# Modulation rows computed on TensorE, waits carried by the instructions, GpSimd's state copy moved ahead of a halo add, and one PSUM copy moved from ScalarE to VectorE

## What was changed

Four things change. (1) The 8 modulation blocks are made on TensorE alone: for each of 8 chunks of 128 input channels and each of 4 quarters of a block, one float32 product with one column of `silu(c)` as weights, summed in PSUM; VectorE's sums are gone, and the product stands one tile earlier and behind the transposes of the next tile. (2) On ScalarE, VectorE and GpSimd, the last wait ahead of an instruction is carried by the instruction instead of being an instruction of its own, in some 70 places of the code. (3) In the third step GpSimd copies the backward state ahead of the add of the halo columns. (4) The transposes of k are copied by VectorE at the end of the third step, not by ScalarE at the start of the fourth.

```diff
 # TensorE
                 def mod(n):
-                    h.wait_ge(dve_mac, 8 * n + 8)
+                    h.wait_ge(wst_in, 16 * (n + 1))
                     h.wait_ge(dve_b6, USE6["m", n])
...
-                    for j in range(4):
-                        mm = h.matmul(banks[6][32 * j:32 * j + 1, 0:128], ones[:, 0:1], macc[:, j * 128:(j + 1) * 128], start=True, stop=True)
+                    for kc in range(8):
+                        for j in range(4):
+                            mm = h.matmul(banks[6][32 * j:32 * j + 1, 0:128], cact[:, kc:kc + 1], wst[:, kc, j * 128:(j + 1) * 128],
+                                          start=kc == 0, stop=kc == 7)
                     mm.then_inc(pe_b6, 1)
...
                     gates(i - 1)
-                    if i % 3 == 0 and i > 8:
-                        mod(i // 3 - 3)
                     if i + 1 < NT:
                         hT_tr(i + 1)
...
+                    if i % 3 == 2:
+                        mod(i // 3 - 2)
                     proj(M, i)
                     mix(i - 1, 0)
...
 # bv_read(prev), the wait of s(B), and dC_F
-                        h.wait_ge(act_tr, kT_no(prev[1]))
+                        h.wait_ge(dve_kt, prev[1] + 1)
 # ScalarE
                 def C_F(t):
                     hF, i = t // 32, t % 32
-                    h.wait_ge(dve_hF, 31 * hF + i + 1)
-                    h.activation(CbfF[(31 * hF + i + 1) % 2][:, :, 0:257], ChatF, AF.Copy, scale=gsc["sF"][:, i * 4 + hF:i * 4 + hF + 1]).then_inc(act_cF, 1)
+                    h.activation(CbfF[(31 * hF + i + 1) % 2][:, :, 0:257], ChatF, AF.Copy, scale=gsc["sF"][:, i * 4 + hF:i * 4 + hF + 1])._wait_ge(dve_hF, 31 * hF + i + 1).then_inc(act_cF, 1)
...
-                        elif m == 3:
-                            kt_ev(B)
 # VectorE
-                def mod_acc(n, kc):
...
-                        h.scalar_tensor_tensor(macc, wst[:, kc, :], cact[:, kc:kc + 1], macc, ALU.mult, ALU.add).then_inc(dve_mac, 1)
...
+                def kt_ev(B):
+                    h.tensor_copy(ktS[SLOTS[B // 8][B % 8]].rearrange("p a b -> p (a b)"), bank_bf(BVUSE["T", B, 0][0]))._wait_ge(pe_tr, kT_no(B)).then_inc(dve_kt, 1)
...
                     if t >= 33:
                         mx_out(t - 1)
+                    if m == 2 and prep:
+                        kt_ev(B)
 # GpSimd
-                    if t < 124 and m in (1, 2):
-                        halo_add(4 * (t // 4 + 1) + 2 * m - 1)
+                    if t < 124 and m == 1:
+                        halo_add(4 * (t // 4 + 1) + 1)
                     if 32 <= t < 128 and t % 32 < 31:
                         C_B(t)
+                    if t < 124 and m == 2:
+                        halo_add(4 * (t // 4 + 1) + 3)
```

More of the change, by code:

```diff
@@ L316, in build_program @@
         act_ld, act_sq, act_cp, act_cast = [sem("act_" + n) for n in ("ld", "sq", "cp", "cast")]
-        dve_ws, dve_row, dve_nv, dve_mul, dve_add, dve_cast, dve_bn, dve_ln, dve_vn, dve_b6, dve_y, dve_mac = [
-            sem("dve_" + n) for n in ("ws", "row", "nv", "mul", "add", "cast", "bn", "ln", "vn", "b6", "y", "mac")]
+        dve_ws, dve_row, dve_nv, dve_mul, dve_add, dve_cast, dve_bn, dve_ln, dve_vn, dve_b6, dve_y = [
+            sem("dve_" + n) for n in ("ws", "row", "nv", "mul", "add", "cast", "bn", "ln", "vn", "b6", "y")]
         pool_ms, pool_rs, pool_mul, pool_add, pool_rs2 = [sem("pool_" + n) for n in ("ms", "rs", "mul", "add", "rs2")]
@@ L326, in build_program @@
             sem("act_" + n) for n in ("zc", "sl", "vB", "cF", "cB", "hf", "tg", "qq")]
-        dve_hl, dve_cv, dve_vF, dve_P, dve_hF, dve_hB, dve_den, dve_hs, dve_mx, dve_tgs = [
-            sem("dve_" + n) for n in ("hl", "cv", "vF", "P", "hF", "hB", "den", "hs", "mx", "tgs")]
+        dve_hl, dve_cv, dve_vF, dve_P, dve_hF, dve_hB, dve_den, dve_hs, dve_mx, dve_tgs, dve_kt = [
+            sem("dve_" + n) for n in ("hl", "cv", "vF", "P", "hF", "hB", "den", "hs", "mx", "tgs", "kt")]
         pool_uc, pool_cv, pool_cB, pool_tgs, pool_ya, pool_y2, pool_qr = [sem("pool_" + n) for n in ("uc", "cv", "cB", "tgs", "ya", "y2", "qr")]
@@ L1113, in _ @@
                         cp(i + 5)
-                    if i == 30:
+                    if i == 29:
                         gate_exp(0)
@@ L1212, in eps_in @@
                 def eps_in(i):
-                    h.wait_ge(act_sq, i + 1)
-                    h.tensor_scalar(ss[:, 32 + i:33 + i], ss[:, i:i + 1], 1.0 / D, EPS, ALU.mult, ALU.add).then_inc(dve_nv, 1)
+                    h.tensor_scalar(ss[:, 32 + i:33 + i], ss[:, i:i + 1], 1.0 / D, EPS, ALU.mult, ALU.add)._wait_ge(act_sq, i + 1).then_inc(dve_nv, 1)
                 def mul_a(i):
-                    h.wait_ge(act_cp, i + 1)
                     if i == 0:
                         h.wait_ge(dve_row, 6)
-                    h.tensor_tensor(xbuf(i), xbuf(i), A1b, ALU.mult).then_inc(dve_mul, 1)
+                    h.tensor_tensor(xbuf(i), xbuf(i), A1b, ALU.mult)._wait_ge(act_cp, i + 1).then_inc(dve_mul, 1)
                 def add_b(i):
                     h.wait_ge(dve_mul, i + 1)
-                    h.wait_ge(act_ld, 9)
-                    h.tensor_tensor(xh[i], xbuf(i), B1b, ALU.add).then_inc(dve_add, 1)
+                    h.tensor_tensor(xh[i], xbuf(i), B1b, ALU.add)._wait_ge(act_ld, 9).then_inc(dve_add, 1)
                 def cast(n):
@@ L1235, in bn @@
                     sb = (i % 4) * 16
-                    h.wait_ge(act_ev, 2 * pair_no(V, i) + hh + 1)
-                    h.bn_stats(st2[:, sb + 6 * hh:sb + 6 * hh + 6], gv[bufs(i)[1]][:, hh * 512:(hh + 1) * 512]).then_inc(dve_bn, 1)
+                    h.bn_stats(st2[:, sb + 6 * hh:sb + 6 * hh + 6], gv[bufs(i)[1]][:, hh * 512:(hh + 1) * 512])._wait_ge(act_ev, 2 * pair_no(V, i) + hh + 1).then_inc(dve_bn, 1)
                 def ln_stats(i):
                     sb, kv = (i % 4) * 16, bufs(i)[1]
[L1241 to L1244, removed]
+                    h.bn_aggr(st2[:, sb + 12:sb + 14], st2[:, sb:sb + 12])._wait_ge(dve_bn, 2 * i + 2).then_inc(dve_ln, 1)
+                    h.tensor_scalar(st2[:, sb + 14:sb + 15], st2[:, sb + 13:sb + 14], EPS, None, ALU.add)._wait_ge(dve_ln, 3 * i + 1).then_inc(dve_ln, 1)
                     h.scalar_tensor_tensor(gv[kv], gv[kv], st2[:, sb + 12:sb + 13], lgs, ALU.subtract, ALU.mult).then_inc(dve_ln, 1)
@@ L1250, in ln_out @@
                     h.wait_ge(pool_rs2, i + 1)
-                    h.wait_ge(dve_ln, 3 * i + 3)
                     if i >= TB:
                         h.wait_ge(mix_out_s[k], 16 * ((i - 5) // 2 + 1))
-                    h.scalar_tensor_tensor(vn[k], gv[kv], st2[:, sb + 15:sb + 16], lbs, ALU.mult, ALU.add).then_inc(dve_vn, 1)
+                    h.scalar_tensor_tensor(vn[k], gv[kv], st2[:, sb + 15:sb + 16], lbs, ALU.mult, ALU.add)._wait_ge(dve_ln, 3 * i + 3).then_inc(dve_vn, 1)
                 def mix_ev(i, rnd):
@@ L1331, in conv_left @@
                     z, ac = banks[n % 2], acc[n % 3]
-                    h.wait_ge(act_zc, n + 1)
-                    h.scalar_tensor_tensor(ac[:, 1:512], z[:, 0:511], cws[:, cti * 3:cti * 3 + 1], ac[:, 1:512], ALU.mult, ALU.add).then_inc(dve_cv, 1)
+                    h.scalar_tensor_tensor(ac[:, 1:512], z[:, 0:511], cws[:, cti * 3:cti * 3 + 1], ac[:, 1:512], ALU.mult, ALU.add)._wait_ge(act_zc, n + 1).then_inc(dve_cv, 1)
                 def conv_right(n):
@@ L1338, in conv_right @@
                     z, ac = banks[n % 2], acc[n % 3]
-                    h.wait_ge(dve_cv, 2 * n + 1)
-                    h.scalar_tensor_tensor(ac[:, 0:511], z[:, 1:512], cws[:, cti * 3 + 2:cti * 3 + 3], ac[:, 0:511], ALU.mult, ALU.add).then_inc(dve_cv, 1)
+                    h.scalar_tensor_tensor(ac[:, 0:511], z[:, 1:512], cws[:, cti * 3 + 2:cti * 3 + 3], ac[:, 0:511], ALU.mult, ALU.add)._wait_ge(dve_cv, 2 * n + 1).then_inc(dve_cv, 1)
                 def vF_ev(B, pr):
@@ L1418, in h_B @@
                         h.wait_ge(act_qq, tB - 1)
-                    h.wait_ge(dve_den, 3 * t + 3)
-                    h.scalar_tensor_tensor(hs[t % 2], banks[5][:, 0:256], sml[:, so + 3:so + 4], hfi[t % 3], ALU.mult, ALU.add).then_inc(dve_hs, 1)
+                    h.scalar_tensor_tensor(hs[t % 2], banks[5][:, 0:256], sml[:, so + 3:so + 4], hfi[t % 3], ALU.mult, ALU.add)._wait_ge(dve_den, 3 * t + 3).then_inc(dve_hs, 1)
                 def tg_half(t):
-                    h.wait_ge(act_tg, t - 31)
-                    h.tensor_scalar(tg[t % 2], tg[t % 2], 0.5, 0.5, ALU.mult, ALU.add).then_inc(dve_tgs, 1)
+                    h.tensor_scalar(tg[t % 2], tg[t % 2], 0.5, 0.5, ALU.mult, ALU.add)._wait_ge(act_tg, t - 31).then_inc(dve_tgs, 1)
                 def mx_out(t):
@@ L1499, in _ @@
                     h.wait_ge(pe_row, 7 + j)
-                    h.wait_ge(act_ld, 3)
-                    h.scalar_tensor_tensor(A1b[:, cs], banks[3 + j][:, :], 1.0, A1b[:, cs], ALU.add, ALU.mult).then_inc(dve_row, 1)
```

(64 more changed lines are left out.)

171 lines of the change are left out of this document (51 added, 120 removed).

## The computation

```python
mod = silu(c) @ w_ada + b_ada                    # (B, 6*1024): shift, scale, gate, twice
sh1, sc1, g1, sh2, sc2, g2 = jnp.split(mod, 6, axis=-1)
h = modulate(rmsnorm(x, norm1_g), sh1, sc1)
qk, v_a, o_a, u_b, v_b, mg_pre, if_pre = jnp.split(h @ w_in, cuts, axis=-1)
q_a, k_a = jnp.split(silu(centred_conv(qk, conv_w, conv_b)), 2, axis=-1)
hA = mlstm_bidirectional(heads(q_a) * dh ** -0.5, heads(k_a), heads(v_a), gates)   # 4 heads x 256
y_a = rms_per_head(hA) * mh_g * sigmoid(o_a)
y_b = spatial_gating(gelu(u_b), gelu(v_b), ln_v_g, ln_v_b, w_s, b_s)
x = x + g1 * ((sigmoid(gate_a) * y_a + sigmoid(gate_b) * y_b) @ w_out)
h2 = modulate(rmsnorm(x, norm2_g), sh2, sc2)
x = x + g2 * (square(relu(h2 @ w1)) @ w2)
out = rmsnorm(x, normf_g)
```

## Baseline

| | before |
|---|---|
| time, median of 3 runs | 2442.67 us |
| the profiled execution: time / span of its slowest core | 2444.72 us / 2443.2 us |
| busy, share of span: TensorE, VectorE, ScalarE, GpSimd | 91%, 57%, 46%, 39% |
| TensorE busy, 200 to 400 us (first stage) | 167.86 of 200 us |
| TensorE busy, 800 to 1000 us (second stage) | 184.70 of 200 us |
| TensorE busy, 1600 to 2000 us (third stage) | 397.48 of 400 us |
| VectorE busy in the same three stretches | 154.14, 150.97, 151.37 us |

### One profiled run, no edit

One profiled execution on the slowest core, in us unless ns is written; L12 is line 12 of the kernel. 1 busy time (PEld: TensorE's weight loads), 2 busy tenths in 40 slices (PEclk: granted clock), 3 DMA queues, 4 the chain that ended last, 5 costly groups with the idle time before them and its releaser, 6 DMA issues.

```text
span 2443.2 us, 49193 instructions; the slowest of 8 cores (2426.4 to 2443.2 us)
## 1 busy us (share of the span) xinstructions
PE 2219.1 (91%) x14596; PEld 1329.6 (54%) x14596; DVE 1386.5 (57%) x3013; ACT 1132.8 (46%) x2288; POOL 949.5 (39%) x1281
## 2 busy tenths in 40 slices
PE   5988889878899989989967899999999999999997
PEld 1444444445555555555533466666666666666664
DVE  3777777867777777767756633333333333333333
ACT  4644444367666666656644423333333333333332
POOL 1645555311177666656665511222222222122220
PEclk7999999999999999999999999999999999999998
DMA  9534343223433444444464541111111111111100
GB/s 306 173 98 121 96 138 102 80 56 62 87 71 77 111 107 99 111 106 98 98 159 136 182 132 53 53 50 52 49 53 53 53 53 53 53 43 41 33 34 35
DMA packets 106960, 217.88 MB, mean 89 GB/s; under 512 B 15431, under 2 KB 63111, under 8 KB 99854
## 3 DMA queue, kind: packets, MB, share of 16 engines
q1 hardware_dynamic: 102702, 185.07, 23.6%
q0 software_dynamic: 4000, 29.66, 7.6%
HBM read 195.04 MB, written 78.66 MB: 112 GB/s over the span
## 4 chain that ended last, share of the span: by engine, by line
PE 72%; DVE 9%; issue 9%; ACT 3%; DMA 3%; POOL 2%; SPq 1%; DVEq 0%; ACTq 0%; POOLq 0%
PE ps L632 18%; PE ps L646 17%; PE ps L473 8%; PE ps L384 8%; PE ps L583 6%; PE ps L483 4%; PE ps L605 4%; DVE arena L1286 2%; DVE arena L1262 1%; DVE arena L1340 1%; ACT arena L935 1%; DMA arena<-w_ada 1%; PE ps L517 1%; PE ps L558 1%; PE ps L542 1%
## 5 line engine op out<-in xcount | busy, mean ns | idle before, releaser
L646 PE MATMUL ps<-arena 128*128 128x512 bf16 x2036 | 525.0, 379 | 8.3 <-DVE arena L1476 4.3
L632 PE MATMUL ps<-arena 128*128 128x256 bf16 x4096 | 531.3, 273 | 0.0
L1467 DVE SCALAR_TENSOR_TENSOR arena<-ps,arena 128x256 bf16<-128x256 f32 x512 | 216.6, 423 | 547.9 <-ACT arena L1000 532.0
L1000 ACT ACTIVATE arena<-ps 128x256 f32<-128x256 f32 x512 | 197.2, 385 | 636.5 <-PE ps L632 636.4
L632 PEld LDWEIGHTS ps<-arena 128*128 128x128 bf16 x4096 | 398.7, 98 | 142.0 <-issue 0.8
L384 PE MATMUL ps<-arena 128*128 128x512 bf16 x1536 | 359.1, 389 | 3.5 <-DVE arena L1231 3.5
L646 PEld LDWEIGHTS ps<-arena 128*128 128x128 bf16 x2036 | 199.0, 98 | 146.4 <-issue 17.7
L583 PE MATMUL ps<-arena 128*128 128x512 bf16 x1024 | 252.5, 391 | 15.1 <-DMA arena<-wg_d 11.7
L473 PE MATMUL ps<-arena 128*128 128x512 bf16 x1024 | 241.2, 379 | 8.0 <-DVE arena L1340 7.9
L384 PEld LDWEIGHTS ps<-arena 128*128 128x128 bf16 x1536 | 149.3, 100 | 173.6 <-issue 20.8
L1863 POOL TENSOR_TENSOR arena<-arena 128x1024 f32<-128x1024 f32 x30 | 70.6, 2354 | 329.2 <-DVE arena L1476 327.1
(11 more groups left out here) (163 smaller groups left out, 3457.2 us busy)
## 6 DMA issues: line engine op xcount, KB each, us to landing
arena<-x SPq DMA_DIRECT2D x64, 512.0 KB, 4.4
arena<-w_ada SPq DMA_DIRECT2D x8, 2048.0 KB, 10.4
w_d<-w POOLq DMA_DIRECT2D x32, 512.0 KB, 6.1
hf_d<-arena SPq DMA_DIRECT2D x120, 128.0 KB, 1.8
arena<-hf_d SPq DMA_DIRECT2D x120, 128.0 KB, 3.0
out<-arena SPq DMA_DIRECT2D x30, 512.0 KB, 2.9
arena<-w_d SPq DMA_DIRECT2D x13, 1024.0 KB, 7.0
arena<-w_vum SPq DMA_DIRECT2D x12, 1024.0 KB, 17.1
```

The lines of the kernel that those rows point to most:

```text
L632: mm = h.matmul(banks[f1_bank(q)][:, 0:256], w1t(ft, kc), h2T[(15 - n) % 2][:, kc, :], start=kc == 0, stop=kc == 7)
L646: mm = h.matmul(banks[4 + 2 * s_ + hh][:, 0:512], fT[q % 4][:, s_ * 128:(s_ + 1) * 128], w2t(ft, hh), start=ft == 0, stop=ft == 31)
L1000: h.activation(sq4[q % 3], banks[f1_bank(q)][:, 0:256], AF.Square).then_inc(act_sq4, 1)
L1467: h.scalar_tensor_tensor(fT[q % 4], banks[f1_bank(q)][:, 0:256], 0.0, sq4[q % 3], ALU.is_gt, ALU.mult).then_inc(dve_f, 1)
```

## Timing with the edit

The edit saved 2.8% of the run time.

The kernel takes 2370.72 us instead of 2442.66: a ratio of 0.9723 to the kernel before, with a 95% interval of 0.9671 to 0.9775, which is 2.8% less by the ratio; the two medians lie 72 us apart. (The ratio also takes in the slowest of the kernel's four executions, 2386.23 us; the other three took 2368.52 to 2371.14.) The forecast was 2413 us with 2386 as its lower end: the direction was right, the size less than half.

A forecast was written before the change was run, and what follows sets the result against it. The prediction took TensorE to set the pace everywhere, with gains only from its waits in the first two stages. 2443 - 11 (modulation) - 13 (GpSimd's order) - 6 (copy), zero for carried waits, gave 2413 us, range 2386 to 2434.

The forecast's parts named there:

- forecast 11 us: First stage: net gain of 11 us from 13 and 10 us less waiting, against 12 us of added TensorE products.
- The wait ahead of the modulation products: First stage: TensorE's 19.2 us wait for VectorE to empty bank 6 loses some 13 us.
- TensorE's added products: First stage: eight times the products cost at most 26 us more over eight blocks, put at 12 us because they overlap.
- The strongest way to the other side: First stage: float32 products don't overlap, 306 ns a pass, 137 us more, kernel 2538 us; slower by over 2%: chance 0.05.
- The wait ahead of the mixing products: First stage: TensorE's 17.9 us wait for VectorE's earlier evictions loses 10 us.
- forecast 13 + 6 us: Second stage: num_B's 16.8 us wait for GpSimd's copy loses some 13, the scores' 10.9 us wait for ScalarE's copy 6.

## Looking back

### Why the prediction was right in direction and too small

The forecast was a gain of 30 us: 11 from the modulation in the first stage, 19 from GpSimd's order and the copy of the transposes in the second, none from the carried waits. The measured gain was 72 us. The main cause of it is the modulation: with that part alone the kernel took 2410.5 us and the first stage fell from 434.5 to 400.8 us, 34 us of the 74 by which the three stages shrank. VectorE's sums had made its evictions late, and TensorE waited for them: in the mean of the 8 cores its idle time in that stage fell from 50.1 to 16.4 us. GpSimd's order and the copy together gave 22 us, and the carried waits some 13 to 17.

**The modulation, forecast 11 us, measured 34.** The forecast said that VectorE falls behind because of its sums, and that was right, but it sized what follows from it too small: with the products on TensorE but left at their old place, ahead of the transposes, the first stage still fell to 407.0 us. Its terms, for the whole stage and by the waits of the slowest core of each run:

- The wait ahead of the modulation products was to lose 13 us; it went from 22.4 to 9.5 us, 12.9 less. Right.
- TensorE's added products were to cost 12 us; they are busy 15.4 us for eight blocks, where before seven took 3.2, so eight 3.7: 11.7 us. Right. The strongest way to the other side, products that don't overlap, didn't happen: 64 passes of 128 columns took 1.93 us, 30 ns each. (That one is listed at 272 ns doesn't by itself show it, since products that follow one another overlap in these traces: bf16 products of 512 columns, listed at 379 ns, come every 227 ns, 16 in 3.63 us. From that rate 128 columns would take 57 ns, an estimate.) The Trainium skill, page "TensorEngine Tiling (Array Packing)", section "Key Properties", says that different tiles can load weights and multiply in parallel; this trace agrees, at 30 ns against 57.
- The wait ahead of the mixing products was to lose 10 us. This step failed: it went from 24.5 to 1.9 us, 22.6 less. The forecast read only a part of the stage (17.9 us) and supposed that nearly half of the wait would stay, without a row that said so. VectorE's work in the stage fell from 330 us to 267 with the modulation moved (272 in the kernel after). Some sums had also been long: where one ran beside a 1024-column operation of GpSimd it took 1.79 or 2.85 us, elsewhere about 0.75, and evictions that the mixing products waited for stood behind it.
- The clock had no term, and this too failed. Behind 3.46 us of waiting the eight transposes that follow a modulation product took 1.03 us instead of 0.61, at a granted clock of 0.50, the lower of TensorE's two levels. The mean granted clock of the stage was 0.970 before and 0.991 with the modulation moved; a stage of 434.5 us at 0.970 loses 0.030 x 434.5 = 13.0 us against full speed, one of 400.8 us at 0.991 loses 3.6: an estimate of 9.4 us given back, good to a few us because the clocks are listed to two digits.

Together 12.9 + 22.6 - 11.7 + 9.4 = 33.2 us, against 33.6 measured in the mean of the cores. That they meet so closely is partly chance: the slowest cores themselves differ by 38.6 us. In the mean of the cores the account closes without the estimate: idle time fell by 33.7 us, and busy time stayed at 384 us although 11.7 us of products were added, so the other products took that much less (the projections 359.1 us before and 349.0 with the modulation moved, on the slowest cores).

**GpSimd's order and the copy of the transposes, forecast 13 + 6 us, measured 22 together.** The sum was about right, in part by luck: the two were priced as if each were worth its own wait, and neither alone gave its price. GpSimd's order alone gave nothing (2444.3 us): the wait of num_B, the backward output products, for GpSimd's state copy fell from 16.8 to 2.0 us, but TensorE then waited longer ahead of the scores for ScalarE's copy of the transposes of k, and that wait grew from 10.9 to 26.9 us. The copy on VectorE alone gave 9.5 us (2433.05 us). Only with both did the two waits fall together, to 2.0 and 2.8 us, and the second stage by 21.7. The forecast also supposed that VectorE takes about as long as ScalarE for the copy: it takes 683 ns, ScalarE 1010. The Trainium skill, page "VectorE: DVE Perf Modes", section "The perf-mode tier table", gives a copy with a PSUM operand at most twice the base rate. By the cycle formula for copies out of PSUM in its section "The TRN2 errata — SBUF-src ops pay a fixed extra latency per instruction", (120 + 1024/2) cycles at 0.96 GHz, an estimate is 658 ns; the trace agrees with it to 4%.

**The carried waits, forecast none, measured some 13 to 17 us.** The forecast set them to zero because no row priced them. This step failed too. With every carried wait made an instruction of its own again, the kernel after took 2387.9 us instead of 2370.7: 17.2 us, or 13 when each is set against the kernel before in its own series. Its second stage grew by 15.8 us, 9.0 of it idle time of TensorE; the rest came with a lower granted clock (0.970 instead of 0.976), whose cause stays open. The hand-over of a state sum took 0.10 us to ScalarE and 0.18 to GpSimd with separate waits, 0.03 and 0.10 with carried ones. The Trainium skill, page "Perfetto Trace Analysis", section "Per-engine timelines", states that an instruction of VectorE or ScalarE waits for its semaphore in a queue, already decoded, while behind an instruction that the sequencer alone handles the next one is decoded only after it. If an instruction that only waits is of the second kind, the measured 0.07 to 0.08 us fit that; no run here shows the decoding itself. That these hand-overs of each of the 128 steps make up the microseconds was argued, not shown; 5.5 of the 9.0 us of idle time lay in num_B's wait for VectorE. In the kernel before, the carried waits alone shortened the second stage by 7 us: there the scores' wait for ScalarE's copy took back most of what GpSimd's earlier copy gave.

### What to carry to other kernels

When one engine is late in front of several waits of the bottleneck, price taking work off it by all of those waits over the whole stage, and add what the bottleneck's clock gives back when its long waits go. When a wait is removed, look for the next wait in the same step before it is counted: here one of 16.8 us was worth nothing until the 10.9 us behind it were removed as well. Where dependent work passes between engines in every step, let the instruction carry its last wait: here that was worth some 13 to 17 us of 2388, and whether it is worth more when other waits are cleared first isn't shown.

### What the runs showed of the hardware that was not expected

Float32 products with one weight column, spread over four column groups, ran at 30 ns a pass of 128 columns (64 passes in 1.93 us), about half of the 57 ns estimated from the rate of the bf16 products. VectorE copied 128x1024 bf16 values out of PSUM in 683 ns, a third less than ScalarE's 1010 ns. VectorE's float32 sums of 128x512, two operands, took 2.85 or 1.79 us beside a 1024-column operation of GpSimd and about 0.75 us without one. A carried wait saved 0.07 us on ScalarE and 0.08 us on GpSimd in the hand-over of a state sum.
